# Applying the block inverse once in the recurrence of an RWKV-7 layer: V = LK1 Z + (LK2, b1) in place of X and W

## The chip, the cores and the metric

One core of a Trainium2 chip runs the whole program in one launch. The metric is the device time of one execution in microseconds (us). Engines: PE (TensorE, matrix products from SBUF into PSUM), ACT (ScalarE) and DVE (VectorE), which both read PSUM and write SBUF, POOL (GpSimd) and SP (which issues DMAs).

## The reference

A two-layer block (an RWKV-7 mixer over 512 latent and 256 context tokens, then a differential attention) is followed by two more attention layers. The change is inside the RWKV-7 recurrence, which runs per head in two directions:

```python
def step(S, inp):
    r_t, w_t, k_t, v_t, kk_t, a_t = inp
    sa = jnp.einsum("bhvk,bhk->bhv", S, kk_t)
    S = (S * w_t[:, :, None, :]
         - sa[..., None] * (kk_t * a_t)[:, :, None, :]
         + v_t[..., None] * k_t[:, :, None, :])
    return S, jnp.einsum("bhvk,bhk->bhv", S, r_t)
```

There are 16 heads of 64 channels and 768 tokens. The kernel works on chunks of 64 tokens: inside a chunk the recurrence is a unit triangular system, which is inverted in blocks of 1, 2, 4, ... 32; from chunk to chunk only the 64x64 state is handed on.

## The kernel before, in words

`Scan` (L1108 to L1766) holds the recurrence. The work is cut into 24 units `u`: each has four heads (two of the 128-partition groups `p`, two heads `j` in each), one tile of 128 tokens for each direction `d`, and two chunks `c` in a tile. So a unit has 16 small systems of 64x64, and nearly every PE step is 16 products of 64x64 by 64x64 or 64x128, written as four at a time in the four quarters of the array. In the profile each such fp32 product is two matmul records, so a step of 16 products shows x32; whole-array transposes show as one each.

A unit passes three generators, each the same list of steps on every engine:

- **prepare** (`pe_prepare` L1231, with `act_prepare` L1292 and `dve_prepare` L1319), 7 steps: T1 (L1243, turns k and b) and its copy to `bkl` by ACT (L1300); T2 (L1248, L1250, turns v and a) and its copy to `vax` (L1303); L (L1256, the matrix A b) masked into `self.L` by DVE (L1334); LK (L1264) masked into `self.LK` (L1337); B (L1271) masked into `bkl` (L1340); row (a step of the modulation, only for odd u below 12, L1277, records under L612); X (L1284, LK times v) copied to `vax` by ACT (L1315). All use PSUM banks 0 and 1, one step after the other.
- **invert** (`pe_invert` L1397, `act_invert` L1468, `dve_invert` L1499), 15 steps: idL (L1404), tE (L1409), lv1, then up1, lv2, up2, lv3, ... up4, lv5, up5, and E6x (L1431, the inverse times X and the turned a, copied to `W` by ACT, L1494), QG (L1441, added to `ARI` by DVE, L1527), oH (L1452 to L1463, 128 records: local output o and local state H, four products each, added up in banks 6 and 7). `lv` is L1379 with four transposes (L1369); its results go through ACT (L1484) and then DVE (L1519, mask into `Y`) before `up` of the same level (L1394) can start. `up` goes through ACT (L1481, L1489) before the next `lv`.
- **chain** (`pe_chain` L1543), 2 steps c0, c1: state times G and Q (L1558, L1563); DVE scales the new state (L1576) and, after c1, adds the output (L1596, L1599).

In six rounds a **readout** of finished heads follows the prepare (`pe_readout`, r1 and r2, L1617 and L1624; DVE L1657 and others, POOL).

The order of every engine's instructions is written out beforehand by `together` (L1696). For each u, `pace` (L124) deals out the steps of chain(u), of the second part of invert(u+1), of the first 8 steps of invert(u+2), and of prepare(u+3) in proportion to their counts. Each engine runs its queue strictly in that order, so a step that waits holds back everything behind it. `pace` takes the list whose next step is due earliest, (done + 1) / count, and on equal terms the one named first. In an ordinary round (one unit's worth of steps) the order on PE is:

```
idL'' lv4' T1 tE'' up4' T2 c0 lv1'' lv5' L up1'' up5' LK lv2'' c1 E6x' B up2'' QG' (row) lv3'' oH' up3'' X
```

where one stroke is unit u+1, two are u+2, no stroke is prepare(u+3) or chain(u). Of the 24 rounds, six have a readout (u = 6, 8, 12, 14, 18, 20), three more have a row step in the place shown (u = 0, 2, 4), and in the last three parts of the work are missing.

DVE in that order has E1'' Y4' S0 Y1'' Y5' L LK Y2'' S1 out B QG' Y3'': its mask for L is L1334, S0 and S1 are L1576. SP fetches the streams two units ahead (`sp_fetch` L1201, 8 DMAs a unit). POOL zeroes the tiles at the start (L1756 to L1764) and works for the readouts.

Of the kernel before, what the change touches and what calls it, by code (L numbers as in the profile page):

```python
# [38 lines left out]
NRC = 64 + 2048  # L39
# [8 lines left out]
def constants():  # L48
# [12 lines left out]
    masks = []  # L61
    for d in range(2):
        lv = []
        for l in range(6):
            w = 1 << l
            b = (s // (2 * w)) == (q // (2 * w))
            so, qo = (s // w) % 2, (q // w) % 2
            lv.append(b & ((so == 0) & (qo == 1) if d == 0 else (so == 1) & (qo == 0)))
        before, upto = (s < q, s <= q) if d == 0 else (s > q, s >= q)
        masks.append([before, upto, lv[0]] + [lv[l].T for l in range(1, 6)])  # L70
    for z in range(8):
        for d in range(2):
            for x in range(2):
                o = 64 + 256 * z + 128 * d + 64 * x
                rc[:, o:o + 64] = np.tile(masks[d][z], (2, 1))
# [1032 lines left out]
class Scan:  # L1108
# [5 lines left out]
    def __init__(self, K, c):  # L1114
# [7 lines left out]
        self.ARI = K.sb(c, "ARI", [2, 9, 256])  # L1122
        self.L = K.sb(c, "L", [3, 2, 256])
        self.LK = K.sb(c, "LK", [3, 2, 512])
# [4 lines left out]
        self.W = K.sb(c, "W", [2, 512])  # L1129
        self.bkl = K.sb(c, "bkl", [3, 3, 4, 2, 64])  # L1130
        self.vax = K.sb(c, "vax", [3, 3, 4, 2, 64])
        self.QG = K.sb(c, "QG", [2, 2, 2, 256])
        self.gap = K.sb(c, "gap", [1024])
# [9 lines left out]
        self.mL, self.mK, self.mB, self.mE = mask(0, 256), mask(0, 512), mask(256, 256), mask(512, 256)  # L1143
        self.mY = [mask(768 + 256 * i, 256) for i in range(5)]
# [3 lines left out]
        for u in range(24):  # L1148
# [4 lines left out]
            for sem in (s.pp_a, s.pp_a, s.pp_v, s.pp_v, s.pp_v, s.pp_a):  # L1153
                n[sem] += 1
                self.use.append((sem, n[sem]))
# [27 lines left out]
    def place(self, u, d, c):  # L1183

        low = 0 if self.tile(u, 0) < self.tile(u, 1) else 1
        return blk64(4 + 2 * (d ^ low) + c)
# [9 lines left out]
    def arrays(self, u):  # L1196

        i = 2 * (u % 4)
        return [self.ARI[:, :, i + k].rearrange("x p (d t) -> x p d t", d=2) for k in range(2)]

    def sp_fetch(self, e, u):  # L1201
        K, s, w, g, i = self.K, self.K.s, u % 2, u // 6, 2 * (u % 4)
        if u >= 2:

            e.wait_ge(s.pp_mm, self.pp_use[u - 2] + 5)
        if u >= 4:

            e.wait_ge(*self.iv_at(u - 4, v=7))
        for d in range(2):
            src = K.T["str"][2 * g:2 * g + 2, self.tile(u, d)].rearrange("q p n t -> p q n t")  # L1210
            for q in range(2):
                e.dma_start(self.bkv[:, w, d, :, :, q, :], src[:, q, 2 * d:2 * d + 3, :].rearrange(
                    "p n (c t) -> p n c t", c=2)).then_inc(self.scan_in[w], 16)
                e.dma_start(self.ARI[:, q, i:i + 2, 128 * d:128 * d + 128],
# [16 lines left out]
    def pe_prepare(self, e, u):  # L1231
# [9 lines left out]
        for z in range(2):  # L1241
            for d, c in QUADS:
                m = e.transpose(ps[:, z, 128 * (2 * d + c):128 * (2 * d + c) + 128], self.stream(u, 1 - z, d)[:, c], K.ident)  # L1243
# [29 lines left out]
        m.then_inc(s.pp_mm, 1)  # L1273
        yield
        if u in range(1, 12, 2):
            self.free(e, i + 5)
            self.mod.pe_row(e, u // 2, ps[:, 0, 256:384])  # L1277
        yield
        self.free(e, self.x_use(u))
# [9 lines left out]
    def x_use(self, u):  # L1289
        return self.pp_use[u] + 5  # L1290

    def act_prepare(self, e, u):  # L1292
        s, ps, w, i = self.K.s, self.K.psum, u % 3, self.pp_use[u]
        flat = lambda x: x.rearrange("x k q j t -> x (k q j t)")
        both = ps[:, 0:2, :].rearrange("x k n -> x (k n)")
        if u >= 3:

            e.wait_ge(*self.iv_at(u - 3, mm=15))
        e.wait_ge(s.pp_mm, i + 1)
        e.activation(flat(self.bkl[:, w, 1:3]), both, ACT.Copy).then_inc(s.pp_a, 1)  # L1300
        yield
        e.wait_ge(s.pp_mm, i + 2)
        e.activation(flat(self.vax[:, w, 0:2]), both, ACT.Copy).then_inc(s.pp_a, 1)  # L1303
        yield
# [3 lines left out]
        if u in range(1, 12, 2):  # L1308
            if u > 1:
# [4 lines left out]
        e.wait_ge(s.pp_mm, self.x_use(u) + 1)  # L1314
        e.activation(self.vax[:, w, 2].rearrange("x (d p) j t -> x p d (j t)", d=2),  # L1315
                     ps[:, 0:2, 0:256].rearrange("x p (d n) -> x p d n", d=2), ACT.Copy).then_inc(s.pp_a, 1)
        yield

    def dve_prepare(self, e, u):  # L1319
        s, ps, w, i = self.K.s, self.K.psum, u % 3, self.pp_use[u]  # L1320
        twice = lambda m: m.unsqueeze(1).to_broadcast([128, 2, m.shape[-1]])
# [7 lines left out]
        if u == 0:  # L1329
            e.wait_ge(s.s_zero, 10)  # L1330
        if u >= 3:
            e.wait_ge(*self.iv_at(u - 3, mm=15))
# [5 lines left out]
        yield  # L1338
        e.wait_ge(s.pp_mm, i + 5)
        e.copy_predicated(self.bkl[:, w, 0].rearrange("x q j t -> x j q t"),  # L1340
                          self.mB.rearrange("x (q t) -> x q t", t=64).unsqueeze(1).to_broadcast([128, 2, 4, 64]),
                          ps[:, 0:2, 0:256].rearrange("x j (q t) -> x j q t", t=64)).then_inc(s.pp_v, 1)
# [4 lines left out]
    def pool_prepare(self, e, u):  # L1347
        for z in range(7):
# [4 lines left out]
    def iv_at(self, u, a=None, v=None, mm=None):  # L1353
# [4 lines left out]
        if v is not None:  # L1358
            return V, 7 * (u // 2) + v
        return M, 15 * (u // 2) + mm  # L1360

    def pe_level(self, e, u, l, b):
# [7 lines left out]
        for d, q in QUADS:  # L1370
            for c, h in TILES:
# [7 lines left out]
                m = e.matmul(ps[half(h), x + c, blk64(2 * d + q)], self.L[half(c), w, j, blk64(2 * d + p)], rhs,  # L1379
# [3 lines left out]
    def pe_update(self, e, u, l):  # L1383
# [3 lines left out]
        old = self.DE[:, u % 2, l % 2]  # L1387
        for d, q in QUADS:
            for h, c in TILES:
# [3 lines left out]
                z = (E, Y) if l < 5 else (Y, E)  # L1393
                m = e.matmul(ps[half(c), x + h, blk64(2 * d + q)], *z, start=True, stop=True)  # L1394
        m.then_inc(self.iv[u % 2][0], 1)

    def pe_invert(self, e, u):  # L1397
# [3 lines left out]
        if u >= 2:  # L1401
            e.wait_ge(*self.iv_at(u - 2, v=7))
        for c, j in TILES:
            m = e.matmul(ps[half(j), x + c, 0:256], K.ident[half(c), half(c)], self.L[half(c), w, j, :], start=True, stop=True)  # L1404
# [23 lines left out]
        e.wait_ge(*self.use[self.x_use(u)])  # L1428
        for d, j in QUADS:
            for c, p in TILES:  # L1430
                m = e.matmul(ps[half(p), x + c, 128 * (2 * d + j):128 * (2 * d + j) + 128],  # L1431
                             self.E6[half(c), j, blk64(2 * d + p)],
                             self.vax[half(c), w, 1:3, 2 * d + p, j, :],
# [4 lines left out]
        for d, c in QUADS:  # L1438
            for p, j in TILES:
                out = ps[half(j), x + p, :].rearrange("x (a b) -> x a b", a=2)[:, :, blk64(2 * d + c)]  # L1440
                m = e.matmul(out, self.W[half(p), c, 128 * (2 * d + j):128 * (2 * d + j) + 64],  # L1441
                             self.bkl[half(p), w, 0:3:2, 2 * d + c, j, :], start=True, stop=True)
# [6 lines left out]
        for d, c in QUADS:  # L1449
            q, o = blk64(2 * d + c), self.place(u, d, c)  # L1450
            for p, j in TILES:
                e.matmul(ps[half(j), 6 + p, q], self.bkl[half(p), w, 1, 2 * d + c, j, :], self.vax[half(p), w, 0, 2 * d + c, j, :],  # L1452
                         start=(d, c) == (0, 0), stop=False, skip_group_check=True)
            for p, j in TILES:
                W2 = self.W[half(p), c, 128 * (2 * d + j) + 64:128 * (2 * d + j) + 128]
                e.matmul(ps[half(j), 6 + p, q], self.bkl[half(p), w, 2, 2 * d + c, j, :], W2, start=False, stop=False,
                         skip_group_check=True)
            for p, j in TILES:
                e.matmul(ps[half(j), 6 + p, o], self.vax[half(p), w, 0, 2 * d + c, j, :],
                         self.LK[half(p), w, j, blk64(4 + 2 * d + c)], start=False, stop=False, skip_group_check=True)  # L1460
            for p, j in TILES:
                W2 = self.W[half(p), c, 128 * (2 * d + j) + 64:128 * (2 * d + j) + 128]
                m = e.matmul(ps[half(j), 6 + p, o], W2, self.bkl[half(p), w, 0, 2 * d + c, j, :], start=False, stop=False,  # L1463
                             skip_group_check=True)
# [3 lines left out]
    def act_invert(self, e, u):  # L1468
# [25 lines left out]
        e.activation(self.W[:, :, :], banks, ACT.Copy).then_inc(a, 1)  # L1494
# [4 lines left out]
    def dve_invert(self, e, u):  # L1499
# [23 lines left out]
        e.wait_ge(*self.iv_at(u, mm=14))  # L1523
        if u >= 2:
            e.wait_ge(s.ch_mm, 2 * (u - 1))
        r = 2 * (u % 4) + 1
        e.tensor_tensor(self.QG[:, u % 2], banks.rearrange("x p (k n) -> x p k n", k=2), self.ARI[:, :, r:9:8 - r],  # L1527
                        ALU.add).then_inc(v, 1)
        yield

# [1672 lines left out]
```

## Time and profile before

| | |
|---|---|
| median of 3 runs | 2504.0 us (2496.74 to 2504.55) |
| the profiled execution | 2506.32 us, its span 2504.5 us |
| granted clock of PE, mean | 0.939 of full speed |
| PE, DVE, ACT, POOL busy | 85%, 52%, 45%, 27% of the span |
| PE matmul records | 25824 |
| the recurrence | about 496 to 1178 us of the span |
| one round, mean | (1171.2 - 553.9) / 23 = 26.8 us, from the copy to W of the first unit to that of the last |

Times are microseconds from the start of the span. A row of the timeline merges neighbouring instructions of one engine and line; `xN` is their count, and a bracket gives the idle time ahead of the first and who ended it. Busy time of PE counts modelled ends. "issue" is idle time in which the engine waited for nothing that the profile shows.

### The profile page before, as it was taken

The page shows a single profiled execution, that of the slowest core. Times are in us where ns is not written, and L with a number is a line of the kernel's source. Part 1 is how long each engine was busy: PE and PEld are TensorE (multiplying, and loading weights), DVE is VectorE, ACT ScalarE, POOL GpSimd, SP SyncE. Part 2 cuts the span into 40 slices and gives each one's busy share as a digit, 9 for nine tenths or more (in the row PEclk, how much of TensorE's full clock was granted, in tenths as well). Part 3 has the DMA queues.
Part 4 walks back from the last instruction along what each step waited for, and adds up shares of the span by engine and source line. Part 5 has one row for each costly group of instructions (what it writes and reads, how often), then busy time and mean ns, then how long its engine had stood idle before and what let it go on. Part 6 is the DMA issues. An engine that isn't in the chain of part 4 may idle for free.

```text
span 2504.5 us, 59235 instructions
## 1 busy us (share of the span) xinstructions
PE 2127.5 (85%) x25824; PEld 1607.2 (64%) x25824; DVE 1303.3 (52%) x2180; ACT 1133.6 (45%) x1885; POOL 681.5 (27%) x412
## 2 busy tenths in 40 slices
PE   8799999267887888886879999997898898898878
PEld 2587777156766767775767666664666665666666
DVE  1357878523434444443346666663457652466752
ACT  2466767323433333443245545453355553355552
POOL 0335444210001111013233222223433432433332
PEclk9899999688998999998899999997999998899998
DMA  7215444553232322214222111112222211222222
GB/s 258 77 59 154 148 145 139 157 167 85 80 110 80 84 65 58 74 44 154 76 91 61 53 53 55 51 34 85 68 80 64 79 65 59 73 80 72 64 68 68
DMA packets 156162, 221.37 MB, mean 88 GB/s; under 512 B 84480, under 2 KB 109312, under 8 KB 155136
## 3 DMA queue, kind: packets, MB, share of 16 engines
q1 hardware_dynamic: 144800, 174.32, 22.5%
q0 software_dynamic: 9952, 40.11, 5.3%
q8 instruction: 204, 3.34, 0.5%
q10 hardware_dynamic: 1152, 3.15, 0.3%
q14 instruction: 54, 0.44, 0.1%
HBM read 164.85 MB, written 42.21 MB: 83 GB/s over the span
## 4 chain that ended last, share of the span: by engine, by line
PE 41%; DVE 10%; ACT 8%; issue 6%; POOL 2%; DMA 1%; DVEq 0%; ACTq 0%; POOLq 0%; SPq 0%
PE ps L259 6%; PE ps L261 6%; PE ps L260 6%; PE ps L2272 2%; PE ps L1379 2%; PE ps L2809 2%; PE ps L2232 1%; PE ps L2786 1%; PE ps L1369 1%; PE ps L1394 1%; ACT p L2292 1%; DVE pc L2875 1%; PE ps L398 1%; ACT wbh L239 1%; POOL wbl L244 1%
## 5 line engine op out<-in xcount | busy, mean ns | idle before, releaser
L244 POOL TENSOR_TENSOR wbl<-wb,wbh 128x1024 fp32r<-128x1024 f32 x128 | 308.7, 2412 | 655.6 <-ACT wbh L239 651.8
L259 PE MATMUL ps<-hTh,wah 128*128 128x512 f32 (+1 forms) x512 | 180.6, 353 | 17.2 <-POOL wal L244 10.7
L259 PE MATMUL ps<-hT2h,wbh 128*128 128x512 f32 x416 | 180.3, 433 | 10.8 <-POOL wbl L244 10.8
L260 PE MATMUL ps<-hTl,wah 128*128 128x512 f32 (+1 forms) x512 | 174.9, 342 | 0.0
L261 PE MATMUL ps<-hTh,wal 128*128 128x512 f32 (+1 forms) x512 | 174.8, 341 | 0.0
L259 PE MATMUL ps<-hT1h,wbh 128*128 128x512 f32 (+1 forms) x432 | 168.0, 389 | 3.1 <-POOL hT1l L2413 3.1
L239 ACT ACTIVATE wbh<-wb 128x1024 fp32r<-128x1024 f32 x128 | 134.6, 1052 | 68.7 <-PE ps L1951 43.4
L261 PE MATMUL ps<-hT2h,wbl 128*128 128x512 f32 x416 | 164.7, 396 | 0.0
L346 POOL TENSOR_TENSOR ro<-ro 128x256 f32<-128x256 f32 (+1 forms) x12 | 11.9, 995 | 561.0 <-DVE ro L330 561.0
L260 PE MATMUL ps<-hT2l,wbh 128*128 128x512 f32 x416 | 164.0, 394 | 0.0
L244 POOL TENSOR_TENSOR wal<-wa,wah 128x1024 fp32r<-128x1024 f32 x34 | 102.2, 3007 | 219.1 <-ACT wah L239 219.1
L261 PE MATMUL ps<-hT1h,wbl 128*128 128x512 f32 (+1 forms) x432 | 156.4, 362 | 0.0
L1519 DVE COPY_PREDICATED Y<-rc,ps 128x512 f32<-128x512 int32 x120 | 88.1, 734 | 130.9 <-ACT DE L1484 99.9
L260 PE MATMUL ps<-hT1l,wbh 128*128 128x512 f32 (+1 forms) x432 | 156.1, 361 | 0.0
L1484 ACT ACTIVATE DE<-ps 128x512 f32<-128x512 f32 x96 | 57.4, 597 | 166.6 <-PE ps L1379 166.6
L259 PEld LDWEIGHTS ps<-hTh,wah 128*128 128x128 f32 x512 | 99.7, 195 | 41.9 <-issue 17.5
L260 PEld LDWEIGHTS ps<-hTl,wah 128*128 128x128 f32 x512 | 99.9, 195 | 11.0 <-issue 1.4
L261 PEld LDWEIGHTS ps<-hTh,wal 128*128 128x128 f32 x512 | 99.6, 195 | 10.6
L2292 ACT ACTIVATE p<-ps,st,rqa 128x768 f32<-128x768 f32 x64 | 63.5, 992 | 92.0 <-DVE st L2336 91.0
L259 PEld LDWEIGHTS ps<-hT2h,wbh 128*128 128x128 f32 x416 | 79.1, 190 | 39.3 <-POOL wbl L244 14.6
L1481 ACT ACTIVATE DE<-ps 128x512 f32<-128x512 f32 x96 | 57.4, 598 | 99.7 <-PE ps L1394 99.6
L259 PEld LDWEIGHTS ps<-hT1h,wbh 128*128 128x128 f32 x432 | 81.6, 189 | 28.0 <-issue 10.5
(411 smaller groups left out, 5524.8 us busy)
## 6 DMA issues: line engine op xcount, KB each, us to landing
wb<-in_w_in SPq DMA_DIRECT2D x56, 512.0 KB, 3.5
s_str_dram<-s POOLq DMA_DIRECT2D x48, 576.0 KB, 8.7
wm<-in_ada SPq DMA_DIRECT2D x48, 512.0 KB, 4.7
bkv<-s_str_dram SPq DMA_DIRECT2D x96, 192.0 KB, 3.1
wa<-in_rw_in SPq DMA_DIRECT2D x34, 512.0 KB, 4.1
wb<-in_da_in SPq DMA_DIRECT2D x32, 512.0 KB, 3.4
ARI<-s_str_dram SPq DMA_DIRECT2D x96, 128.0 KB, 3.3
wb<-in_w_out SPq DMA_DIRECT2D x16, 512.0 KB, 3.5
```

What stands on the lines that cost most here:

```text
L239: e.activation(self.hi[:, n % 2], self.raw[:, n % 3], ACT.Copy).then_inc(self.K.s.w_hi, 1)
L244: e.tensor_tensor(self.lo[:, n % 2], self.raw[:, n % 3], self.hi[:, n % 2].bitcast(F32), ALU.subtract).then_inc(self.K.s.w_lo, 1)
L259: e.matmul(z, wh[:, k, :], hi[:, k, a:b], start=k == 0, stop=False)
L260: e.matmul(z, wh[:, k, :], lo[:, k, a:b], start=False, stop=False)
L261: m = e.matmul(z, wl[:, k, :], hi[:, k, a:b], start=False, stop=k == 7)
L1379: m = e.matmul(ps[half(h), x + c, blk64(2 * d + q)], self.L[half(c), w, j, blk64(2 * d + p)], rhs, start=True, stop=True)
L1481: e.activation(self.DE[:, u % 2, 1 - l % 2, :, 0:256], banks[:, :, 0:256], ACT.Copy).then_inc(a, 1)
L1484: e.activation(self.DE[:, u % 2, 1 - l % 2, :, 256:512], banks[:, :, 256:512], ACT.Copy).then_inc(a, 1)
L1519: e.copy_predicated(self.Y[:, l - 1], twice(self.mY[l - 1]), banks[:, :, 0:256]).then_inc(v, 1)
L2272: m = e.matmul(psum[:, 3, :], v[:, n, :], self.aT[b][:, n, :], start=n == 0, stop=n == 5)
L2292: e.activation(self.p[cc][z % 3][:, :], psum[:, 4 + 2 * cc:6 + 2 * cc, :].rearrange("p a n -> p (a n)")[:, 0:768], ACT.Exp, scale=self.rq[ ...
L2809: m = e.matmul(psum[64 * j:64 * j + 64, 6, q0:512], v[:, y, 64 * j:64 * j + 64], self.aT[(2 * P + j) % 3][:, y, q0:512], start=y == 0, sto ...
```

## The change

Before, X = LK v is made in prepare, the inverse is applied to (X, a), and o and H are each sums of two products. After, the inverse is applied once, to the two b streams (masked b r, and turned b) and gives Z; then V = LK1 Z + (LK2, b1), and o and H are one product of v with a half of V each; Q and G come from a and Z. So:

- prepare has 6 steps: L and LK become NK (16 products by 128 columns, one mask), B becomes BK (32 products by 64 columns, one mask of 128x1024), X and its copy by ACT are gone.
- invert has 16 steps: E6x becomes Z, a new step V follows (16 products by 128 columns, then an addition by DVE of 128x1024), QG is added by DVE in two instructions of 128x512, and oH has 64 records in place of 128.
- the counts given to `pace` change: 8 in place of 7 for the second part of invert, 6 in place of 7 for prepare; the waits follow the new counts.
- POOL zeroes NK and BK in place of L, LK and bkl; the tables in `rc` are 256 columns wider; ARI, QG and the banks' halves are laid out anew.

The diff, cut to its core:

```diff
 def pe_prepare(self, e, u):
-                m = e.matmul(ps[half(c), j, blk64(2 * d + p)], self.stream(u, 0, d)[half(j), c, p, :],
-                             A[half(j), p, d, blk64(c)], start=True, stop=True)
+                out = ps[half(c), j, :].rearrange("x (a b) -> x a b", a=2)[:, :, blk64(2 * d + p)]
+                m = e.matmul(out, A[half(j), p, d, blk64(c)], self.bkv[half(j), u % 2, d, self.both(d), c, p, :],
+                             start=True, stop=True)
...
         self.free(e, i + 3)
-        for d, c in QUADS:
-            for j, p in TILES:
-                out = ps[half(p), j, :].rearrange("x (a b) -> x a b", a=2)[:, :, blk64(2 * d + c)]
-                m = e.matmul(out, self.stream(u, 1, d)[half(j), c, p, :], self.ARI[half(j), p, 2 * (u % 4):2 * (u % 4) + 2, blk64(2 * d + c)], start=True,
-                             stop=True)
+        for n in range(2):
+            for d, c in QUADS:
+                for j, p in TILES:
+                    m = e.matmul(ps[half(p), j, blk64(4 * n + 2 * c + d)], self.stream(u, 1 - n, d)[half(j), c, p, :],
+                                 R[half(j), p, d, blk64(c)], start=True, stop=True)
         m.then_inc(s.pp_mm, 1)
         yield
-        self.free(e, i + 4)
-        for d, c in QUADS:
-            for j, p in TILES:
-                m = e.matmul(ps[half(p), j, blk64(2 * d + c)], self.stream(u, 0, d)[half(j), c, p, :],
-                             R[half(j), p, d, blk64(c)], start=True, stop=True)
-        m.then_inc(s.pp_mm, 1)
-        yield
...
-        for d, j in QUADS:
-            for p, c in TILES:
-                m = e.matmul(ps[half(c), p, blk64(2 * d + j)], self.LK[half(p), w, j, blk64(2 * d + c)],
-                             self.vax[half(p), w, 0, 2 * d + c, j, :], start=True, stop=True)
-        m.then_inc(s.pp_mm, 1)
...
 def act_prepare(self, e, u):
-        e.wait_ge(s.pp_mm, self.x_use(u) + 1)
-        e.activation(self.vax[:, w, 2].rearrange("x (d p) j t -> x p d (j t)", d=2),
-                     ps[:, 0:2, 0:256].rearrange("x p (d n) -> x p d n", d=2), ACT.Copy).then_inc(s.pp_a, 1)
...
 def dve_prepare(self, e, u):
-        e.copy_predicated(self.L[:, w], twice(self.mL), ps[:, 0:2, 0:256]).then_inc(s.pp_v, 1)
+        e.copy_predicated(self.NK[:, w].rearrange("x j (n t) -> x (j n) t", n=2),
+                          self.mN.unsqueeze(1).to_broadcast([128, 4, 256]),
+                          ps[:, 0:2, :].rearrange("x j (n t) -> x (j n) t", n=2)).then_inc(s.pp_v, 1)
         yield
         e.wait_ge(s.pp_mm, i + 4)
-        e.copy_predicated(self.LK[:, w], twice(self.mK), ps[:, 0:2, :]).then_inc(s.pp_v, 1)
-        yield
-        e.wait_ge(s.pp_mm, i + 5)
-        e.copy_predicated(self.bkl[:, w, 0].rearrange("x q j t -> x j q t"),
...
+        e.copy_predicated(self.BK[:, w, 0:2].rearrange("x n (q j t) -> x j (n q) t", j=2, t=64),
...
 def pe_invert(self, e, u):
         e.wait_ge(*self.iv_at(u, a=10))
-        e.wait_ge(*self.use[self.x_use(u)])
+        e.wait_ge(*self.use[self.pp_use[u] + 1])
+        e.wait_ge(*self.use[self.pp_use[u] + 3])
+        for d, j in QUADS:
+            for p, c in TILES:
+                m = e.matmul(ps[half(c), x + p, 128 * (2 * d + j):128 * (2 * d + j) + 128],
+                             self.E6[half(p), j, blk64(2 * d + c)], self.BK[half(p), w, 1:4:2, blk64(4 * c + 2 * d + j)],
+                             start=True, stop=True)
+        m.then_inc(mm, 1)
+        yield
+        e.wait_ge(*self.iv_at(u, a=11))
         for d, j in QUADS:
             for c, p in TILES:
...
+                m = e.matmul(out, self.NK[half(c), w, j, blk64(4 + 2 * d + p)],
+                             self.Z[half(c), p, 128 * (2 * d + j):128 * (2 * d + j) + 128], start=True, stop=True)
         m.then_inc(mm, 1)
         yield
-        e.wait_ge(*self.iv_at(u, a=11))
...
+        e.wait_ge(*self.iv_at(u, v=7))
+        for d, p in QUADS:
+            for c, j in TILES:
+                out = ps[half(j), x + c, :].rearrange("x (a b) -> x a b", a=2)[:, :, blk64(2 * p + d)]
+                m = e.matmul(out, self.vax[half(c), w, 1, 2 * d + p, j, :],
+                             self.Z[half(c), p, 128 * (2 * d + j):128 * (2 * d + j) + 128], start=True, stop=True)
...
 def dve_invert(self, e, u):
         e.wait_ge(*self.iv_at(u, mm=14))
+        if u:
+            e.wait_ge(*self.iv_at(u - 1, mm=16))
+        e.tensor_tensor(self.V[:, :, :, :], banks.rearrange("x c (n t) -> x c n t", n=2),
+                        self.BK[:, w, 0:3:2].rearrange("x n (c t) -> x c n t", c=2), ALU.add).then_inc(v, 1)
+        yield
+        e.wait_ge(*self.iv_at(u, mm=15))
...
+        for c in range(2):
+            m = e.tensor_tensor(self.QG[:, u % 2, c], banks[:, c].rearrange("x (k q t) -> x k q t", k=2, q=4),
...
 def together(self, prepare, invert, chain, readout):
         run(prepared(0))
-        pace(inverse(0, 8), (prepared(1), 7))
-        pace(inverse(0, 7), inverse(1, 8), (prepared(2), 7))
+        pace(inverse(0, 8), (prepared(1), 6))
+        pace(inverse(0, 8), inverse(1, 8), (prepared(2), 6))
         for u in range(24):
             parts = [(chain(u), 3)]
             if u + 1 < 24:
-                parts.append(inverse(u + 1, 7))
+                parts.append(inverse(u + 1, 8))
             if u + 2 < 24:
                 parts.append(inverse(u + 2, 8))
             if u + 3 < 24:
-                parts.append((prepared(u + 3), 11 if self.read_with(u + 3) else 7))
+                parts.append((prepared(u + 3), 10 if self.read_with(u + 3) else 6))
             pace(*parts)
```

## Rows read from the trace of the kernel before

**Rows 1.** Busy time by stretch (us, instructions), granted clock last but two: whole recurrence.

```profile
553.90:1171.20 617.30, 506.33 (x17244) 427.89 (x17235) 251.21 (x350) 229.38 (x350) 51.58 (x43) 0.94 0.28 78
```

**Rows 2.** Timeline of an ordinary round: start us, us, instructions, [idle <-releaser].

```profile
1011.20 0.69 PE L1379 MATMUL ps<-DE,L 64*64 64x64 f32 x32
...
1011.71 0.65 PE L1256 MATMUL ps<-ARI,bkv 64*64 64x64 f32 x32
1011.96 0.60 ACT L1484 ACTIVATE DE<-ps 128x512 f32<-128x512 f32 x1 [1.76 <-PE ps L1379]
...
1012.18 1.04 PE L1394 MATMUL ps<-Y,E 64*64 64x64 f32 x32
1012.65 0.73 DVE L1519 COPY_PREDICATED Y<-rc,ps 128x512 f32<-128x512 int32 x1 [1.15 <-ACT DE L1484]
...
1014.05 1.10 PE L1264 MATMUL ps<-ARI,bkv 64*64 64x128 f32 x32
...
1015.09 0.66 PE L1369 MATMUL ps<-con,DE 128*128 128x128 f32 x4
1015.23 1.34 DVE L1337 COPY_PREDICATED LK<-rc,ps 128x1024 f32<-128x1024 int32 x1 [1.23 <-PE ps L1264]
...
1016.19 0.65 PE L1558 MATMUL ps<-S,QG 64*64 64x64 f32 x16
...
1017.12 1.06 PE L1431 MATMUL ps<-vax,E 64*64 64x128 f32 x30
1017.75 0.41 DVE L1576 TENSOR_TENSOR S<-ps,pcA 128x256 f32<-128x256 f32 x1
...
1018.08 0.68 DVE L1599 TENSOR_TENSOR oT<-oT,ps 128x512 f32<-128x512 f32 x1
1018.25 1.02 ACT L1494 ACTIVATE W<-ps 128x1024 f32<-128x1024 f32 x1 [1.21 <-PE ps L1431]
...
1019.32 1.28 PE L1441 MATMUL ps<-bkl,W 64*64 64x128 f32 x32 [0.21 <-ACT W L1494]
...
1020.53 0.66 PE L1369 MATMUL ps<-con,DE 128*128 128x128 f32 x4
1020.64 1.23 DVE L1527 TENSOR_TENSOR QG<-ps,ARI 128x1024 f32<-128x1024 f32 x1 [1.19 <-PE ps L1441]
...
1021.63 0.30 PE L1452 MATMUL ps<-vax,bkl 64*64 64x64 f32 x8
```

**Rows 3.** Waits of PE in the recurrence: us in total, times, longest us.

```profile
PE ps L1394 <- issue: 14.0, 9, 5.4
PE ps L1394 <- DVE Y L1519: 13.9, 21, 1.5
...
PE ps L1284 <- issue: 8.0, 4, 2.9
PE ps L1463 <- issue: 6.2, 5, 1.9
...
PE ps L1452 <- issue: 1.8, 2, 1.2
...
PE ps L627 <- issue: 0.3, 1, 0.3
```

**Rows 4.** DMA queue, kind: packets, MB, share of 16 engines' span, from the page.

```profile
q8 instruction: 204, 3.34, 0.5%
```

**Rows 5.** Groups by line, recurrence: count, busy us, mean ns, idle before.

```profile
L612 PE MATMUL ps<-wm,s 128*2 128x128 f32 x320 | 9.9, 272 | 2.6 <-DVE bkl L1340 2.1 <-issue 0.5
...
L1657 DVE SCALAR_TENSOR_TENSOR ro<-ps,oT 128x256 f32<-128x256 f32 (+1 forms) x12 | 6.1, 552 | 11.3 <-PE ps L1617 11.3
```

**Rows 6.** Busy time by stretch, as rows 1: three single rounds.

```profile
745.40:777.70 32.30, 24.98 (x712) 20.76 (x716) 14.26 (x21) 12.87 (x19) 8.22 (x7) 0.84 0.39 113
885.20:913.60 28.40, 21.57 (x804) 18.46 (x795) 11.11 (x16) 9.88 (x15) 0.00 (x0) 1.00 0.20 50
1018.20:1042.30 24.10, 20.70 (x767) 17.73 (x760) 9.92 (x14) 9.23 (x14) 0.00 (x0) 1.00 0.33 91
```

More of the change, by code:

```diff
@@ L69, in constants @@
         before, upto = (s < q, s <= q) if d == 0 else (s > q, s >= q)
-        masks.append([before, upto, lv[0]] + [lv[l].T for l in range(1, 6)])
-    for z in range(8):
+        masks.append([before.T, upto, upto, lv[0].T] + lv[1:])
+    for z in range(9):
         for d in range(2):
             for x in range(2):
-                o = 64 + 256 * z + 128 * d + 64 * x
+                o = 64 + 256 * z + (64 * d + 128 * x if z in (1, 2) else 128 * d + 64 * x)
                 rc[:, o:o + 64] = np.tile(masks[d][z], (2, 1))
@@ L1347, in pool_prepare @@
     def pool_prepare(self, e, u):
-        for z in range(7):
+        for z in range(6):
             yield
@@ L1387, in pe_update @@
         old = self.DE[:, u % 2, l % 2]
+        if l == 5:
+            for d, c in QUADS:
+                for h, q in TILES:
+                    m = e.matmul(ps[half(q), x + h, blk64(2 * d + c)], self.Y[half(h), 4, c, blk64(2 * d + q)],
+                                 old[half(h), q, blk64(4 + 2 * d + c)], start=True, stop=True)
+            m.then_inc(self.iv[u % 2][0], 1)
+            return
         for d, q in QUADS:
@@ L1392, in pe_update @@
                 E = self.E1[half(h), 2 * d + q, c, :] if l == 1 else old[half(h), q, blk64(4 + 2 * d + c)]
-                z = (E, Y) if l < 5 else (Y, E)
-                m = e.matmul(ps[half(c), x + h, blk64(2 * d + q)], *z, start=True, stop=True)
+                m = e.matmul(ps[half(c), x + h, blk64(2 * d + q)], E, Y, start=True, stop=True)
         m.then_inc(self.iv[u % 2][0], 1)
@@ L1401, in pe_invert @@
         if u >= 2:
-            e.wait_ge(*self.iv_at(u - 2, v=7))
+            e.wait_ge(*self.iv_at(u - 2, v=8))
         for c, j in TILES:
-            m = e.matmul(ps[half(j), x + c, 0:256], K.ident[half(c), half(c)], self.L[half(c), w, j, :], start=True, stop=True)
+            m = e.matmul(ps[half(j), x + c, 0:256], K.ident[half(c), half(c)], self.NK[half(c), w, j, 0:256], start=True, stop=True)
         m.then_inc(mm, 1)
@@ L1437, in pe_invert @@
         e.wait_ge(*self.iv_at(u, a=11))
[L1438 to L1442, printed above, removed]
+        for d, j in QUADS:
+            for c, p in TILES:
+                out = ps[half(p), x + c, :].rearrange("x (a b) -> x a b", a=2)[:, :, blk64(2 * d + j)]
+                m = e.matmul(out, self.NK[half(c), w, j, blk64(4 + 2 * d + p)],
[8 more added lines that the diff above has]
+                             self.Z[half(c), p, 128 * (2 * d + j):128 * (2 * d + j) + 128], start=True, stop=True)
         m.then_inc(mm, 1)
@@ L1449, in pe_invert @@
         for d, c in QUADS:
-            q, o = blk64(2 * d + c), self.place(u, d, c)
             for p, j in TILES:
[L1452 to L1456, printed above, removed]
+                e.matmul(ps[half(j), 6 + p, self.place(u, d, c)], self.vax[half(p), w, 0, 2 * d + c, j, :],
+                         self.V[half(p), c, 0, blk64(2 * d + j)], start=(d, c) == (0, 0), stop=False,
                          skip_group_check=True)
             for p, j in TILES:
[L1459 to L1464, printed above, removed]
+                m = e.matmul(ps[half(j), 6 + p, blk64(4 + 2 * d + c)], self.V[half(p), c, 1, blk64(2 * d + j)],
+                             self.vax[half(p), w, 0, 2 * d + c, j, :], start=False, stop=False, skip_group_check=True)
         m.then_inc(mm, 1)
@@ L1533, in none_invert @@
     def none_invert(self, e, u):
-        for _ in range(15):
+        for _ in range(16):
             yield
@@ L1557, in pe_chain @@
                 for j in range(2):
-                    e.matmul(ps[half(j), 6 + p, blk64(2 * d + c)], G[half(j), p, blk64(2 * d + c)],
-                                 S[half(j), sc, 2 * p + d, :], start=False, stop=False, skip_group_check=True)
+                    e.matmul(ps[half(j), 6 + p, blk64(4 + 2 * d + c)], self.QG[half(j), u % 2, c, 1, 2 * p + d, :],
+                             S[half(j), sc, 2 * p + d, :], start=False, stop=False, skip_group_check=True)
             for d, p in QUADS:
```

107 lines of the change are left out of this document (50 added, 57 removed).

## The prediction

> **What bounds the kernel now.** I read the busy time by stretch first. The change touches only the recurrence, and there PE is busy 506.3 of 617.3 us, DVE 251.2, ACT 229.4 [rows 1]: PE is the engine to watch, and its idle 111 us are 4.8 us of each 26.8 us round. Next the waits of PE. They are of two kinds. Fifteen rows end in "issue", from 14.0 us (L1394) down to 0.3 us (L627), 56.3 us together: PE stood still with nothing to wait for [rows 3]. The other eight, 53.6 us, are waits for DVE or ACT; the longest is 13.9 us in 21 times, 0.66 us each, for the mask into Y ahead of `up` [rows 3]. Last the timeline of one round, to see what the fixed order of PE hides [rows 2]. A step of 32 records by 64 columns takes 0.47 us from its start to the next one's (1011.71 to 1012.18), one by 128 columns 1.04 us (1014.05 to 1015.09), an `lv` with its transposes 1.10 us (1015.09 to 1016.19), c1 0.93 us (to 1017.12). From the start of the step that follows `lv` until `up` can start it takes 1.7 us: ACT from 1011.96 for 0.60, DVE from 1012.65 for 0.73, to 1013.38, counted from 1011.71. So the order lives on covers: each pair of dependent steps needs about 1.7 us (`lv` to `up`) or 0.9 us (`up` to `lv`, one ACT copy) of other PE work between them.
>
> **What the change removes.** Prepare: L, LK, B and X take 0.47 + 1.04 + 0.47 + 0.47 = 2.45 us; NK and BK take 1.04 + 0.94 = 1.98 us. Invert: oH falls from 128 to 64 records, 1.88 to 0.94 us at 0.47/32 us each; V adds 1.04 us; Z costs what E6x did. PE work per unit: -0.47 + 0.10 = -0.37 us, times 24 is **-9 us**. ACT loses the 128x512 copy for X (0.60 by its like in [rows 2]) and nothing waits longer for that. DVE exchanges masks of 0.73 + 1.34 + 0.73 for two of 1.34, gets V (1.23, as the QG addition of the same shape) and splits QG into two of 0.68 (the output addition of 128x512): +1.2 us a unit on an engine that is busy 41% of the stretch [rows 1, 2]. Its total is free; its place in the queue is not.
>
> **What the change moves.** With the counts 3, 8, 8, 6, the rule of `pace` gives PE in an ordinary round: lv4' idL'' T1 up4' tE'' c0 T2 lv5' lv1'' up5' up1'' NK Z' lv2'' c1 BK V' up2'' (row) QG' lv3'' oH' up3''. DVE: Y4' E1'' S0 Y5' Y1'' NK Y2'' S1 out BK V' QG' Y3''. I go through the covers that change.
>
> - E6x to QG had B and up2 for the copy to W and still waited 0.21 us [rows 2]. Z to V has lv2, c1 and BK, 3 us: **-0.2**.
> - lv5 to up5 had L and up1, 0.94 us, and waited 0.66 us. Now only lv1 is between: **+0.5**.
> - V to QG is new. QG waits for the DVE addition, because it writes the same banks. Between them PE has only up2. Count from the start of the step behind c1 (1017.12). DVE reaches S1 at +0.63 and ends the output at +1.64 (1018.76), as in the trace; then stands the mask of BK, 1.34, then V, 1.23: +4.25 with the gaps. PE needs BK 0.94, V 1.04, up2 0.47: +2.45. PE waits **+1.8**, and the next unit's steps are all queued behind that wait.
> - lv3 to up3 had oH, 1.88 us, over the 1.7 needed. Now oH is 0.94: **+0.75**. The two QG additions end ahead of Y3 and add nothing.
> - up3 to lv4 had X and idL, 1.06 us, over the 0.9 needed. Now they are neighbours: **+0.9**.
>
> That is +3.7 us for each of the 12 ordinary rounds without a row step, 44 us. In the three with one, the row step (64 records, about 2 us by 9.9 us for 320 [rows 5]) fills the wait for V: 1.9 us each, 6 us. In the six with a readout r1 and r2 fill part, but the readout's two DVE instructions of 0.55 us [rows 5] stand ahead of V too: V's wait 1.3, lv5's shorter by 0.4, lv4 behind it 0.3 later; 1.2 each, 7 us. Waits together: **+57 us**. Nearest rows to the new wait: 0.21 us for the copy to W as the lower end, 1.8 us as the upper; I take the upper, since its parts are single rows and the DVE queue is strict. With 0.21 in the 18 rounds where I have 1.3 or 1.8 the waits come to 31 us; with half as much again for all of them to 85.
>
> **The issue stops.** They stand in and behind the densest steps, those of 64 columns: four rows of oH, 6.2 us to 1.8 us, make 16.8 us; X 8.0 us; L1394 14.0 us [rows 3]. The instruction queue moved 3.34 MB in 204 packets in the span [rows 4], and the recurrence has 17244 of PE's 25824 matmul records [rows 1]. I take the stops as PE running dry of instructions where it runs fastest. Then half of oH's goes (8), X's (8), half of L1394's, which now meets waits (7), and about 5 of the other 17.5 us, by fewer instructions and waits that swallow a stop: **-28 us**, between 0 and -56.
> The Trainium skill ("Runtime: NRT & Kernel Launch", Instruction fetch mechanics) says that instructions come in 16 KiB blocks by the engine's own DMA queue, and that this is hidden since dispatch is slower than the fill. 3.34 MB over 204 packets agrees with the block; 56.3 us of stops with nothing to wait for speak against "hidden". By that rule the stops have another cause and this term would be 0, the sum 28 us higher.
>
> **Edits with one answer.** SP: as many DMAs of the same bytes, issued when BK's product or the QG addition of four units ago is done, two units ahead of use; a late one would cost its few us once, covered by a round of 22 us. POOL's zeroing covers as many elements as before, and only the first mask waits for it. The wider table adds an eighth to one load at the start. The cheaper prepare saves about 3 us at the head (one mask and one product fewer in a row that nothing covers), and the last two units, which have little cover, pay about 5 us for V and its addition: **+2 us**.
>
> **Granted clock.** Rounds of equal kind differ by it: the one of 24.1 us had 3.4 us idle and 1.00, the one of 32.3 us had 7.3 us idle and 0.84, at one of 28.4 us 6.8 us idle still had 1.00 [rows 6]. 0.84 is 2.4 GHz with a third of the time at 1.2 GHz. By the terms above PE idles about 30 us more in the recurrence; some more falls of the clock follow: **+6 us**, between 0 and +40 (a fall as in that round is a third of 32.3 us at half speed, so 5 us lost; eight more of them).
>
> **Sum.** -9 + 57 - 28 + 2 + 6 = +28 us. The profiled execution took 2506.3 us, 2.3 over the median of the runs; against the median 2504.0 the forecast is **2532 us**.
>
> **Rivals.**
> 1. *Faster: PE is paced by its instructions and the new waits fall into the stops.* For it: 56.3 us of issue, more than the waits. Then V comes in time because BK's mask is done before; only lv5 (+0.5) and lv4 (+0.9) stay, less W's 0.2, 12 x 1.2 = 14 us: -9 + 14 - 28 + 2 = -21, 2483 us. It decides from where the new waits are under 29 us in all, about 1.6 us in each of the 18 rounds. Against it: DVE's order puts BK's mask, whose product starts only behind c1, ahead of V, and 2.6 us of DVE work cannot fit into 1.5 us of PE work. 0.18.
> 2. *A draw*: V's wait is half of mine, 15 us less, and ten us more of the stops go: 28 - 25 = +3, 2507 us. 0.07.
> 3. *The stops stay as they are* (the rule above): -9 + 57 + 2 + 6 = +56, 2560 us. For it: the stops also stand at steps that stay (L1394). Against it: where they stand. 0.13.
> 4. *The clock falls in most rounds*: the wait for V and, 3 us later, those for up3 and lv4 bring idle stretches as in the 32.3 us round, in eight more rounds: +40 in place of +6, so +62, 2566 us. Against it: the 28.4 us round. 0.12.
>
> That the change doesn't do what it says I see no way for: the records removed are plain in the loops.
>
> **Numbers.** The forecast's own range, 2508 to 2558, has 0.50. The range 2496 to 2578 leaves out most of rival 1 and the far end of 4. A measurement of this kernel tells 0.3%, 7.5 us, from no change. Slower: the forecast's 0.47 with rivals 3 and 4, 0.72; same: 0.03 and rival 2, 0.10; faster: rival 1, 0.18.
>
> **What would show it.** Of the kernel after: in the waits of PE, a new row for the QG product behind the V addition, some 20 times at 1.3 to 1.8 us; lv4's transposes waiting for the ACT copy in most rounds, 0.5 to 0.9 us; `up` behind Y growing from 13.9 to over 30 us. Issue rows near 28 us. PE busy in the recurrence lower by about 9 us at an equal clock, the stretch from first to last copy of Z about 640 us in place of 617.3. If the QG product waits under 0.5 us, or issue falls to near nothing with waits not grown, the forecast is wrong by rival 1; if issue stays above 45 us, by rival 3; if the mean clock of the stretch is under 0.90, by rival 4.

## The result and the profile after

The changed kernel takes 2484.7 us (median of 6 runs, 2480.3 to 2495.9), the kernel before, measured beside it, 2500.4 us (6 runs). The ratio is 0.9929, interval 0.9908 to 0.9949: faster by 0.7%, where the forecast was slower by 1.1%. The two profiled executions take 2506.32 and 2480.28 us, spans 2504.5 and 2478.5: a difference of 26.0 us, more than the 17.8 us that the ratio gives, since the one was above and the other below its median. The terms below are made against these 26.0 us.

Busy time of the recurrence after, from the first copy of Z to the last, then an ordinary round, then a round with a readout (columns as in [rows 1]: stretch, length, PE, PEld, DVE, ACT, POOL, granted clock, DMA share, GB/s):

```profile
551.60:1144.30 592.70, 485.26 (x15851) 408.74 (x15853) 271.88 (x374) 218.30 (x329) 51.52 (x43) 0.96 0.29 81
994.40:1017.80 23.40, 19.46 (x688) 16.72 (x684) 10.45 (x15) 8.72 (x13) 0.00 (x0) 1.00 0.35 93
731.30:763.80 32.50, 24.52 (x639) 19.52 (x631) 14.56 (x22) 13.05 (x19) 8.22 (x7) 0.84 0.42 125
```

The first row stands against [rows 1]: the stretch fell by 24.6 us to 592.7, PE's busy time by 21.1, the records by 1393, the mean clock rose from 0.94 to 0.96. The first copy comes 2.3 us earlier and what follows the last one is 0.9 us longer, so nearly all of the gain is in here. The second row stands against the round of 24.1 us in [rows 6], the third against the one of 32.3 us, which is as it was, its low clock too.

The waits of PE in the same stretch (us in total, times, longest):

```profile
PE ps L1384 <- DVE Y L1510: 23.2, 20, 4.0
PE ps L1439 <- DVE V L1517: 21.1, 19, 1.6
PE ps L1375 <- DVE Y L1510: 19.1, 21, 1.5
PE ps L1352 <- ACT DE L1471: 16.5, 17, 2.5
PE ps L1243 <- DVE modc L577: 11.0, 5, 4.3
PE ps L1384 <- issue: 4.3, 6, 1.4
PE ps L1453 <- issue: 4.0, 2, 2.3
PE ps L1431 <- issue: 1.8, 3, 1.1
...
PE ps L1439 <- issue: 0.4, 1, 0.4
```

Against [rows 3]: the eight issue rows add up to 11.6 us where fifteen made 56.3, and the waits for DVE and ACT to 93.8 us where they made 53.6. The forecast's new waits are there. L1439 is QG behind V's addition: 19 times, 1.1 us each. L1375 is up5: 19.1 us where before, when all `up` had one line, the whole row was 13.9. L1384 is up1 to up4: four of its waits, 2.9 to 4.0 us each and about 12.8 us together, answer to the four that stood at L1409 before (11.5 us, the transposes tE): before and after, PE waits there for a mask that stands in DVE's queue behind the instructions of a readout. The rest of the row, 10.4 us, is new. L1352 is the transposes of `lv`: 16.5 us where 2.9 stood. The rows of before for these, and two that have no counterpart after:

```profile
PE ps L1409 <- DVE E L1508: 11.5, 4, 3.9
...
PE ps L1243 <- ACT vax L1315: 4.3, 6, 0.7
PE ps L1256 <- ACT vax L1303: 4.1, 6, 0.7
PE ps L1369 <- ACT DE L1481: 2.9, 7, 0.8
```

The timeline of an ordinary round after shows the new waits in place:

```profile
1014.54 1.09 PE L1375 MATMUL ps<-DE,Y 64*64 64x64 f32 x30 [1.06 <-DVE Y L1510]
...
1020.94 0.68 DVE L1599 TENSOR_TENSOR oT<-oT,ps 128x512 f32<-128x512 f32 x1
...
1021.53 1.30 DVE L1323 COPY_PREDICATED BK<-rc,ps 128x1024 f32<-128x1024 int32 x1
1022.33 0.97 PE L1431 MATMUL ps<-Z,NK 64*64 64x128 f32 x25 [1.10 <-issue]
...
1023.45 1.23 DVE L1517 TENSOR_TENSOR V<-ps,BK 128x1024 f32<-128x1024 f32 x1 [0.61 <-PE ps L1431]
...
1024.73 1.10 PE L1439 MATMUL ps<-Z,vax 64*64 64x128 f32 x32 [0.85 <-DVE V L1517]
...
1028.57 0.69 PE L1384 MATMUL ps<-Y,DE 64*64 64x64 f32 x32 [0.60 <-DVE Y L1510]
```

DVE's queue has the output addition (1020.94), then BK's mask (1021.53), then V (1023.45), as the forecast put it. Here an issue stop of 1.10 us inside the step V delayed V itself; PE then waited 0.85 us more for the addition.

| term (us) | forecast | measured | how measured |
|---|---|---|---|
| PE's work | -9 | -11 | busy 506.3 to 485.3 is -21; the clock's part of it stands below |
| waits of PE | +57 | +40 | 53.6 to 93.8 |
| issue stops | -28 | -45 | 56.3 to 11.6 |
| granted clock | +6 | -10 | of 75.1 us at the lower level (1.2 of 2.4 GHz) PE was busy 62.9, of 51.2 us after 42.9: half of 20 |
| head and tail | +2 | -1 | -2.3 ahead of the stretch, +0.9 behind it |
| sum | +28 | -27 | spans: -26.0 |

Three terms are off by 16 or 17 us each, all to the same side. The split of the 21 us between work and clock is an estimate: kernels of the same work (before and e2, the changed kernel and e1) still differ by 4 and 6 us in it. The DMA queue of instructions shrank too: from 204 packets [rows 4] to

```profile
q8 instruction: 192, 3.15, 0.5%
```

**What an issue stop is.** I numbered PE's records (weight loads, matmuls and the semaphore instructions between them) through the trace. There are 52,397 before, and the 204 packets of 16,384 bytes are one for each 256 of them. The stops that the waits call "issue" lie a whole number of 256 records apart: the first record behind each has the number 193 modulo 256, in every kernel here. Before there are 46 such stops over 0.05 us, 56.4 us together, which is the whole of the issue time; after, 20 with 11.9 us. An extract of before, with the packet of the instruction queue (16,384 bytes each) that began last ahead of PE's resuming:

```
PE idle 1002.35 -> 1003.98  record 31425 (193 mod 256)  last packet 1001.73 to 1002.75
...
PE idle 1026.51 -> 1027.95  record 32961 (193 mod 256)  last packet 1025.72 to 1026.68
PE idle 1033.23 -> 1034.01  record 33217 (193 mod 256)  last packet 1031.83 to 1032.79
PE idle 1036.62 -> 1037.22  record 33452 (172 mod 256)  (a wait for Y)
PE idle 1047.17 -> 1048.33  record 34241 (193 mod 256)  last packet 1045.78 to 1047.06
```

Of the 21 stops over 1 us in before, PE resumed 2.2 to 3.5 us after the start of the last packet, 2.4 in the median. A step of 64 columns uses 64 records (32 loads, 32 matmuls) in 0.47 us [rows 2], so a block of 256 in 1.9 us; one of 128 columns takes 1.04 us for as many, 4.2 us a block. The rate to set against these is that of the packets: in the recurrences of all ten kernels here two packets never start less than about 3.2 us apart (1310 distances, the medians 3.9 to 4.1), and PE never passes record 256 (n + 1) + 193 sooner than 2.1 us after the start of packet n (counted from 0). By this estimate a run of 64-column steps outruns its instructions and steps of 128 columns let them catch up. The stops and packets only lie together in these traces; the runs test whether the records are the reason.

### The profile page after: what moved, and what is told of

The parts are those of the page before. It is cut to its first block, busy times and chain, and to the rows that moved or that the text cites. A ratio compares the mean times of both kernels' runs of the same rounds, so it can differ in the third digit from the quotient of the medians.

```text
span 2478.5 us, 56181 instructions
## 1 busy us (share of the span) xinstructions
PE 2104.4 (85%) x24288; PEld 1587.0 (64%) x24288; DVE 1324.7 (53%) x2204; ACT 1121.2 (45%) x1861; POOL 681.2 (27%) x407
## 4 chain that ended last, share of the span: by engine, by line
PE 39%; DVE 12%; ACT 8%; issue 6%; POOL 2%; DMA 1%; DVEq 0%; ACTq 0%; POOLq 0%; SPq 0%
PE ps L259 6%; PE ps L261 6%; PE ps L260 6%; PE ps L2269 2%; PE ps L2806 2%; PE ps L2229 1%; PE ps L2783 1%; PE ps L1362 1%; DVE Y L1510 1%; ACT p L2289 1%; DVE pc L2872 1%; ACT wbh L239 1%; PE ps L398 1%; PE ps L1352 1%; POOL wbl L244 1%
## 5 line engine op out<-in xcount | busy, mean ns | idle before, releaser
L346 POOL TENSOR_TENSOR ro<-ro 128x256 f32<-128x256 f32 (+1 forms) x12 | 11.9, 996 | 537.0 <-DVE ro L330 537.0
L259 PEld LDWEIGHTS ps<-hT2h,wbh 128*128 128x128 f32 x416 | 78.9, 190 | 39.1 <-POOL wbl L244 14.6
L259 PEld LDWEIGHTS ps<-hT1h,wbh 128*128 128x128 f32 x432 | 81.6, 189 | 28.0 <-issue 10.5
```

What stands on the lines that cost most here:

```text
L259: e.matmul(z, wh[:, k, :], hi[:, k, a:b], start=k == 0, stop=False)
```

## The experiments

Theories: **N**, the stops follow from how many records PE gets through in how little time, so fewer records take them away wherever they stand; **W**, the change's new waits took their place, since a waiting PE lets the next block arrive; **P**, a record costs only the array time of its row. Values in the table: matmul records of a unit; ratio to the kernel before, measured beside it (2500.4 us beside the changed kernel, 2506.1 beside e1 to e4, 2505.8 beside e5 to e8), with its interval; and, of the profiled execution, the recurrence's length, issue, waits for engines, and time at the lower clock level, in us.

| kernel | records | ratio | stretch | issue | waits | low clock |
|---|---|---|---|---|---|---|
| before | 748 | 1 | 617.3 | 56.3 | 53.6 | 75.1 |
| after | 684 | 0.9929 (0.9908 to 0.9949) | 592.7 | 11.6 | 93.8 | 51.2 |
| e1 | 684 | 0.9793 (0.9768 to 0.9818) | 566.6 | 27.3 | 51.1 | 39.2 |
| e2 | 748 | 1.0160 (1.0133 to 1.0187) | 654.5 | 44.7 | 81.6 | 107.7 |
| e3 | 748 | 1.0019 (0.9999 to 1.0040) | 628.2 | 39.6 | 73.8 | 55.8 |
| e4 | 716 | 0.9912 (0.9884 to 0.9939) | 592.6 | 18.0 | 80.0 | 20.5 |
| e5 | 684 | 0.9844 (0.9812 to 0.9877) | 570.8 | 23.9 | 67.9 | 58.0 |
| e6 | 718 | 0.9926 (0.9897 to 0.9954) | 590.7 | 39.1 | 59.2 | 58.0 |
| e7 | 748 | 0.9951 (0.9933 to 0.9969) | 607.8 | 49.5 | 38.4 | 62.5 |
| e8 | 716 | 0.9839 (0.9801 to 0.9877) | 577.5 | 28.0 | 41.9 | 41.0 |

**e1: after, its covers restored.** Prepare is dealt out over 10 steps in place of 6 (the added ones empty), the same on every engine, so that its products fall between dependent steps again.

```diff
 def pe_prepare(self, e, u):
         (T1, T2)
+        yield
         self.free(e, i + 2)
...
+        yield
+        yield
+        yield
         self.free(e, i + 3)
...
 def together(self, prepare, invert, chain, readout):
...
-        pace(inverse(0, 8), inverse(1, 8), (prepared(2), 6))
+        pace(inverse(0, 8), inverse(1, 8), (prepared(2), 10))
...
-                parts.append((prepared(u + 3), 10 if self.read_with(u + 3) else 6))
+                parts.append((prepared(u + 3), 14 if self.read_with(u + 3) else 10))
```

> The kernel after with only the order changed: prepare is dealt out over 10 steps in place of 6, so that T1 stands ahead of lv4, NK between lv1 and up5, BK between up2 and the QG product. The waits of PE for the V addition, for Y ahead of up5 and for ACT ahead of lv4 (in the kernel after about 3.4 us of an ordinary round) should fall to about 1 us; work and records are the same. Theory N (the issue stops left because 64 of 748 records a unit, in the densest stretch, are gone): issue rows stay near 12 us and the time falls by most of the waits removed, 35 to 50 us under the kernel after, so about 2440 us. Theory W (the stops left because the new waits give the instruction supply time): issue rows come back to 35 us or more and the time falls by less than 20 us.

Measured: 2453.8 us, 1.4% or 34 us below the changed kernel by the ratios, the fastest of all. The waits of PE in its recurrence, the largest, V's and lv4's:

```profile
PE ps L1391 <- DVE Y L1517: 18.0, 15, 3.9
PE ps L1243 <- DVE modc L577: 11.0, 5, 5.1
PE ps L1382 <- DVE Y L1517: 10.8, 18, 1.5
PE ps L1391 <- issue: 8.7, 8, 2.2
...
PE ps L1446 <- DVE V L1524: 3.0, 7, 1.2
...
PE ps L1359 <- ACT DE L1478: 1.9, 2, 1.2
```

V's wait is 3.0 us where it was 21.1, up5's (L1382) 10.8 where it was 19.1, lv4's (L1359) 1.9 where it was 16.5. With PE's busy time equal (485.1 and 485.3), 43 us less of waits brought 16 us of stops back. Issue came out at 27.3 us, between the 12 of theory N and the 35 of theory W. So W is part of it: a good third of each us of wait stands where a stop would be. And the waits that the forecast saw were real costs of the order, not of the algebra.

**e2: before, with only the count of the change.** It has before's records, and other covers.

```diff
-                parts.append(inverse(u + 1, 7))
+                parts.append(inverse(u + 1, 8))
```

> The kernel before with one count changed: 8 in place of 7 for the second part of invert, as the kernel after has it. Work and records are those of before; lv3 and up3 become neighbours in an ordinary round, a new wait of about 1.7 us, and lv4 comes closer to up3 by idL. Theory N: the stops stay near 56 us, the waits of PE rise by about 30 us from 54 us, and the time rises by about 25 us. Theory W: the new waits take the place of stops, issue falls under 35 us, and the time moves by less than 10 us.

Measured: slower by 1.6%, 40 us. Its recurrence, and the waits that grew:

```profile
554.80:1209.30 654.50, 526.49 (x17213) 443.36 (x17207) 243.47 (x348) 229.43 (x350) 51.50 (x43) 0.92 0.27 73
```

```profile
PE ps L1394 <- DVE Y L1519: 51.8, 45, 4.0
PE ps L1369 <- ACT DE L1481: 14.9, 11, 3.3
PE ps L1379 <- issue: 9.3, 8, 2.8
```

28 us more of waits took 12 us of stops away, the same share as in e1, with the records as before; the 44.7 us left again lie between the two theories (56 and under 35). The time rose by more than the +25 us expected, because the clock fell too: 33 us more at the lower level, and PE's busy time up by 20.2.

**e3 and e4: after, with work put back, in two shapes.** In oH, behind the products of each (d, c), a unit gets products whose weights are zeros: in e3 64 records of 64 columns, in e4 32 of 128, hence 64 or 32 more matmul records for nearly the same array time (0.94 and 1.04 us a unit by [rows 2], 23 and 25 us in all).

```diff
 e3:
+            for o in (2 * d + c, 4 + 2 * d + c):
+                for p, j in TILES:
+                    m = e.matmul(ps[half(j), 6 + p, blk64(o)], self.gap[half(p), 0:64],
+                                 self.vax[half(p), w, 0, 2 * d + c, j, :], start=False, stop=False, skip_group_check=True)
 e4:
+            for p, j in TILES:
+                m = e.matmul(ps[half(j), 6 + p, 256 * c + 128 * d:256 * c + 128 * d + 128], self.gap[half(p), 0:64],
+                             self.vax[half(p), w, 0, 2 * d + c, :, :], start=False, stop=False, skip_group_check=True)
```

> The kernel after with 64 records more per unit, of 64 columns, behind the oH products (weights of zeros, added to the same banks), so that a unit has as many records as before and oH is as long and dense as before. Own time of the added products 0.94 us a unit, 22 us, less the wait for Y ahead of up3 that they cover (0.6 us in most rounds, 10 us). Theory N: the stops come back, issue rows from 12 to 35 us or more, and the time is 30 us or more over the kernel after. Theory W: the waits for V, Y and ACT that stay keep the stops away, issue stays under 20 us, the time is 12 to 22 us over the kernel after.

> The kernel after with 32 records more per unit, of 128 columns, at the same place as the 64 of the other padded kernel: the same time on the array by the row of a step, about 0.95 us a unit, with half the instructions. Theory N: fewer stops than with 64 records, issue rows 15 to 20 us, 10 us or more under the other padded kernel. Theory W: the same as the other padded kernel within 5 us.

Measured: e3 is at the time of before again, 0.9 points over the changed kernel, 23 us, less than the 30 that N expected; e4 isn't slower than the changed kernel (0.9912 against 0.9929). Issue rows of e3, with V's wait, then those of e4:

```profile
PE ps L1439 <- DVE V L1521: 18.5, 18, 1.6
PE ps L1384 <- issue: 17.7, 15, 2.1
...
PE ps L1457 <- issue: 7.0, 5, 3.0
```

```profile
PE ps L1439 <- DVE V L1520: 20.0, 20, 1.6
...
PE ps L1384 <- issue: 4.1, 6, 1.0
PE ps L1375 <- issue: 3.4, 3, 1.4
```

The stops come back to 39.6 us with the narrow records, while V's wait stays, and only to 18.0 with the wide ones. In e3 nearly half of them stand at L1384, an `up` that was not touched. Under P both would cost the same. N is borne out, with one reservation: e4 also spent 31 us less at the lower clock level than the changed kernel, 24 of them with PE busy, worth about 12 us, and its waits are 14 us fewer, so its equal time is not all instruction supply. Of the 35.6 us between the two stretches 21.6 are issue; about 15 of the rest are the clock (PE busy 47.9 us at the lower level in e3, 18.5 in e4).

**e5 and e6: before, with parts of its records taken out.** In e5 two of the four products of oH are left out, in e6 15 of the 16 products of X.

```diff
 e5:
-                e.matmul(ps[half(j), 6 + p, q], self.bkl[half(p), w, 1, 2 * d + c, j, :], self.vax[half(p), w, 0, 2 * d + c, j, :],
-                         start=(d, c) == (0, 0), stop=False, skip_group_check=True)
...
-                e.matmul(ps[half(j), 6 + p, o], self.vax[half(p), w, 0, 2 * d + c, j, :],
-                         self.LK[half(p), w, j, blk64(4 + 2 * d + c)], start=False, stop=False, skip_group_check=True)
 e6:
-        for d, j in QUADS:
-            for p, c in TILES:
+        for d, j in QUADS[:1]:
+            for p, c in TILES[:1]:
```

> The kernel before with half of oH left out (the products k v and v LK2, 64 of its 128 records a unit; the rest of the work, the order and the other waits stay). Own time by the row of a step 0.94 us a unit, 23 us; lv3 to up3 loses cover, a new wait of about 0.75 us in 18 rounds, 13 us. Theory N (64-column records cost more than their row, since PE runs dry of instructions in and behind dense stretches): the issue rows fall from 56 to 35 us or less and the time falls by 20 to 35 us. Theory P (records cost what their row says): the issue rows stay near 50 us and the time falls by about 10 us.

> The kernel before with 15 of the 16 products of X left out (30 of 32 records a unit; the step, its ACT copy and all waits stay). Own time 0.44 us a unit, 11 us; up3 to lv4 keeps idL only as cover, a new wait of 0.3 us in 15 rounds, 5 us. Theory N: the 8 us of issue that stood ahead of X's records go, and some behind; the time falls by 12 to 20 us. Theory P: 6 us.

Measured: e5 -1.56%, 39 us, where its row's array time is 24 x 0.94 = 23 us; e6 -0.74%, 19 us, where it is 24 x 0.47 = 11 us. The waits of e5, then the largest of e6:

```profile
PE ps L1394 <- DVE Y L1513: 20.4, 32, 1.5
...
PE ps L1379 <- issue: 5.5, 6, 2.2
PE ps L1394 <- issue: 5.2, 3, 2.3
```

```profile
PE ps L1394 <- issue: 18.3, 10, 3.9
```

Halving oH took 32 us of stops away and let 14 us of waits grow; the stops at oH's own four rows were 16.8 us in all by [rows 3]. Leaving out X took 17 us, where its row had 8.0, and the row at L1394 grew from 14.0 to 18.3. The stops are not a property of the line at which they stand. That is N again, and by the edit that the change itself makes.

**e7 and e8: e1 with the padding of e3 and e4.** The same two diffs on the kernel with few waits.

> The kernel with prepare spread over 10 steps, and the 64 records of 64 columns more per unit behind oH. The waits that could take in a stop are mostly gone here. Own time 0.94 us a unit, 23 us, less some 8 us of the wait for Y ahead of up3 that it covers. Theory N: issue rises from 27 to 60 us or more and the time to 35 us or more over the spread kernel, at or above 2490 us. Theory P: issue stays near 27 us, the time rises by 15 us.

> The spread kernel with 32 records of 128 columns more per unit at the same place: nearly the same array time, half the instructions. Theory N: issue near 35 us, the time 10 to 20 us over the spread kernel and 20 us or more under its padding by 64 columns. Theory P: both paddings the same within 5 us.

Measured: e7 0.9951 and e8 0.9839 against e1's 0.9793: 40 us for 64 narrow records a unit, 12 us for 32 wide ones. The recurrence of each:

```profile
548.30:1156.10 607.80, 516.60 (x17320) 437.12 (x17321) 272.89 (x373) 219.20 (x329) 51.54 (x43) 0.95 0.29 79
```

```profile
548.80:1126.30 577.50, 504.94 (x16587) 428.03 (x16589) 272.80 (x373) 218.97 (x329) 51.53 (x43) 0.96 0.30 83
```

The pair differs by 30.3 us in the stretch: 21.5 of issue (49.5 and 28.0), 11.7 of PE's busy time, of which the clock explains about 8 (PE busy 51.7 and 34.8 us at the lower level), less 3.5 of waits. Each pair, e3 and e4 as well as these two, differs by 768 matmuls in all and by six packets of the instruction queue (204 and 198), and each by about 21.5 us of issue. The forecast of N for e7, 60 us of issue or more, was too high. With the waits mostly out of the way the price of narrow records shows more plainly than in e3: e7 has 58 stops at the 256-record boundary, the most of any kernel.

## Why the prediction was wrong

- **PE's work, right.** -9 us was forecast and about -11 is left of the busy time's -21 when the clock's part is taken off, the same within the 4 to 6 us by which kernels of equal work differ.
- **Issue stops, the step that failed first.** "Half of oH's goes (8), X's (8), half of L1394's" gave each stop to the line where it stood. e5 and e6 measured the two edits alone: 32 and 17 us, against 8 and 8. They do not simply add up (49, and the whole change 45, waits included), but either is at least twice what the forecast gave. The bound of -56 held it; the value taken was the wrong one. A block boundary falls wherever the count puts it, so the sum of a line's issue rows is not that line's share.
- **Waits, right in kind, too large by 17 us.** V's wait came 19 times, 21.1 us for the 29 forecast (12 x 1.8 + 6 x 1.3). The single waits at up5, up3 and lv4 grew by some 5, 10 and 14 us. Not forecast were two gains: the wait of T1 for X's copy to `vax` (4.3 us before) went with X, and that of L for T2's copy (4.1 us) with the new order; e2, which keeps X and has one count changed, lacks the second too and keeps the first.
- **The swap between them was counted too low.** The forecast let "waits that swallow a stop" share 5 us with the fewer instructions. e1 and e2 put it at 0.37 (16 of 43) and 0.43 (12 of 28) of each us of wait, so about 16 of the 40 us of new waits cost nothing. By that share some 29 of the 45 us are the records' doing; this split is an estimate, since e5 and e6 give more to the records.
- **Clock, wrong in sign.** It was made to follow from 30 us more of idle time. PE's idle in the stretch is 107.4 us where it was 111.0, so that premise fell with the two terms above. Nor were the three rounds that it was read from of equal kind: only the one at 0.84 holds a readout (POOL busy 8.22 us in it, 0.00 in the other two [rows 6]).
- **Rival 1** named 2483 us and faster, for the reason that PE is paced by its instructions. That half is shown as far as the stops go with the records. Its other half, V in time and waits under 29 us in all, is not: they came to +40. It decided from a point that was not reached, and the time came out alike by luck, because the stops and the clock gave more. **Rival 2**, a draw at 2507 us, is out by the interval of the ratio.
- **Rival 3**, the stops stay, is out. The Trainium skill ("Runtime: NRT & Kernel Launch", Instruction fetch mechanics) has instructions arrive in 16 KiB blocks of 256 by the engine's own queue; the trace agrees, with packets of 16,384 bytes and stops 256 records apart. Its statement that the fetch is hidden does not hold here: 56.3 us of stops at the boundaries, and 11.6 to 49.5 us in the other kernels. **Rival 4** is out by the mean clock of 0.96.

What stays open: why the time at the lower level differs as it does. It does not simply follow idle time (e4 is idle 99.9 us of its stretch and has 20.5 us at the lower level, e6 99.6 and 58.0). Each number is from one profile, and no run changed the clock alone. No run moved the block boundaries without changing the records or the order, so how much of one kernel's stops is where its boundaries happened to fall is not shown; nor is what sets the 3.2 us between packets, since no run changed the other transfers.

## What to carry to other kernels

Where PE idles with "issue" in steps of many narrow matmuls, count its instructions as a resource of their own, and price an edit by the records that it removes from the dense stretch, not by the issue row of its line. Set the time that PE takes for 256 of its records against the shortest distance between two packets of its queue (here 1.9 us in steps of 64 columns against 3.2). Fewer, wider records buy time beyond their array time. A stop and a wait share the same idle time, here at about 0.4 us for each us, so neither can be summed alone. When an edit shortens steps that served as cover, deal the order out again: the same algebra was worth 0.7% with the given counts and 2.1% with ten slots for prepare.

## What the runs showed of the hardware that was not expected

- In every kernel here practically all of PE's issue time stands at the boundaries of 256 records, and the long ones end 2.2 to 3.5 us after the start of a 16,384-byte packet (median 2.3 to 2.5 us in every kernel), whatever step stands there. No two packets of that queue start less than about 3.2 us apart in a recurrence.
- Two shapes of the same array time differ widely: 64 records of 64 columns a unit cost 23 and 40 us, 32 of 128 columns nothing and 12 us (e3 and e7, e4 and e8). Of the difference between the stretches about 21.5 us are stops in either pair; most of the rest is the clock.
- e4, with more work than the changed kernel, had the higher clock: 0.946 to 0.951 as the mean of its runs, against 0.940 to 0.945. No run explains it.
